# Bias tiles, bias tables and small later-stage loads issued from the weight queue of SyncE instead of from ScalarE, in a two-network transformer

### What is the reference?

```python
def first_block(x, c, ctx, ...):
    for l in range(DEPTH):
        h = modulate(rmsnorm(x, norm1_g[l]), sh1, sc1)
        p = h @ w_in[l]
        y_conv = conv_branch(p[..., :GLU_END], ...)
        y_attn = merge_heads(neighbourhood_attention(q, k, v, k_c, v_c, na_rpb[l])) @ w_na_out[l]
        x = x + g1 * gated_merge(p[..., QKV_END:], y_conv, y_attn, w_out[l])
        h2 = modulate(rmsnorm(x, norm2_g[l]), sh2, sc2)
        x = x + g2 * conv_ffn(h2, w_up[l], ffn_dw[l], ffn_dw_b[l], w_down[l])
...
        s_win = s_win + bias[None].astype(jnp.float32)        # neighbourhood attention, rpb
...
        logits = jnp.einsum('bqhd,bqkhd->bhqk', qb, kg) * scale + bias    # second network
```

### What does the change do?

ScalarE no longer issues the bias pieces (64), the rows for layer 1's biases, the table by distance, its reads into the bias tile of network 2, and the small inputs of network 2. SyncE issues them between slabs, at places counted in slabs, behind waits on the engines that use the old contents. The first load of constants and the rows of layer 0 stay on ScalarE. A small tile (cs) moves, since its old place lies under the bias buffers. In the second layer of network 2 a third part of the bias tile, which nothing reads there, is no longer loaded.

```diff
-        cs = at("cs", [DC, 32], F32, top[0] - 2 * 256 * 4)
+        cs = at("cs", [DC, 32], F32, work + 8192)
...
-            reps = (N_SLABS - start) // 8
-            with sp.Fori(0, reps) as it:
-                for b in range(8):
-                    load(start + b, it)
-            for i in range(start + reps * 8, N_SLABS):
-                load(i)
+            pos = [start]
+            def loads(upto):
+                reps = (upto - pos[0]) // 8
+                if reps > 1:
+                    with sp.Fori(0, reps) as it:
+                        for b in range(8):
+                            load(pos[0] + b, it)
+                    pos[0] += reps * 8
+                while pos[0] < upto:
+                    load(pos[0])
+                    pos[0] += 1
+            def load_bias(layer, h):
+                if h >= 2:
+                    sp.wait_ge(*after("attn_max", (layer, h - 2, 1)))
+                elif layer:
+                    sp.wait_ge(*after("attn_max", (layer - 1, HEADS - 2 + h, 1)))
+                for t in range(2):
+                    for r in range(2):
...
+                        sp.dma_start(biash[...], src).then_inc(*done(f"bias_in{h % 2}", (layer, h, t, r), 16))
+            def load_bias2(layer, r):
+                lo, n, off = ((S1, N1, T2 - 1 - META), (S2, N2, T2 - 1 - META - P), (S0, N0, T2 - 1))[r]
+                sp.dma_start(bias2[:, :, lo:lo + n], ...).then_inc(*done("bias2_in", (layer, r), 16))
+            for layer in range(DEPTH):
+                gate = first["l1", layer] + GLU_SLABS + 2 * QC + QKV_V_SLABS
+                loads(gate)
+                sp.wait_ge(*after(f"rpb_rows{layer}", HEADS - 1))
+                load_bias(layer, 0)
+                loads(gate + 1)
+                load_bias(layer, 1)
+                for h in range(2, HEADS):
+                    loads(gate + 2 * h + 2)
+                    load_bias(layer, h)
+                if layer == 0:
+                    up_slab = gate + 4 * DC
+                    loads(up_slab + 1)
+                    sp.wait_ge(*after("merged", (0, DC - 1)))
...                                                       # oneh (2), relb
+                    for h in range(HEADS):
+                        loads(up_slab + 2 + h)
+                        sp.dma_start(by_offset[1, h], src).then_inc(*done("rpb_rows1", h, 16))
+                    loads(up_slab + 24)
+                    sp.wait_ge(*after("vec_ready", 0))
+                    sp.dma_start(by_distance, ...).then_inc(*done("vec_out", 0, 16))
+                else:
+                    down_slab = first["l2", 0] - FF_C
+                    loads(down_slab + 7)
+                    sp.wait_ge(*after("up_kept", layer))
+                    sp.wait_ge(*after("vec_out", 0))
...                                                       # H (meta), wi_r, lamp, decay0
+                    for r in range(3):
+                        loads(down_slab + 9 + 2 * r)
+                        load_bias2(0, r)
+            front = first["l2", 0]
+            loads(front + 7)
+            sp.wait_ge(*after("fin1", DC - 1))
...                                                       # tab2
+            loads(front + L2_SLABS - FF2_C)
...                                                       # lamp, wi_r of layer 1
+            front = first["l2", 1]
+            loads(front + 8)
+            sp.wait_ge(*after("chunk", (0, "ff2")))
+            for r in range(2):
+                loads(front + 8 + r)
+                load_bias2(1, r)
+            loads(N_SLABS)
...
-                        if n and n + 1 < HEADS:
-                            load_bias(layer, n + 1)
...
-                load_bias(layer, 0)
...
-                load_bias(layer, 1)
...
-                    act.wait_ge(*after("up_kept", layer))
-                    second_network_tables()
...
-                dve.wait_ge(*after("bias2_in", (layer, 2)))
+                dve.wait_ge(*after("bias2_in", (layer, len(tiles2(layer)) - 1)))
```

More of the change, by code:

```diff
@@ new lines, in load_bias @@
+            def load_bias(layer, h):
[5 more added lines that the diff above has]
+                    for r in range(2):
+                        off = ((layer * HEADS + h) * 7 + 3 - (2 * t + r)) * GRID_W * RPB_PAD + GRID_W - 1
+                        src = bass.AP(by_offset.tensor, off, [[RPB_PAD - 1, GRID_W], [GRID_W * RPB_PAD, 4], [1, GRID_W]])
+                        sp.dma_start(biash[r * GRID_W:(r + 1) * GRID_W, h % 2, t, :]
+                                     .rearrange("p (a b) -> p a b", a=4), src)\
+                            .then_inc(*done(f"bias_in{h % 2}", (layer, h, t, r), 16))
@@ new lines, in load_bias2 @@
+            def load_bias2(layer, r):
+                lo, n, off = ((S1, N1, T2 - 1 - META), (S2, N2, T2 - 1 - META - P), (S0, N0, T2 - 1))[r]
+                sp.dma_start(bias2[:, :, lo:lo + n],
+                             bass.AP(by_distance.tensor, off, [[VLEN - 1, P], [P * VLEN, A_HEADS + B_HEADS], [1, n]]))\
+                    .then_inc(*done("bias2_in", (layer, r), 16))
+            for layer in range(DEPTH):
[12 more added lines that the diff above has]
+                    sp.wait_ge(*after("merged", (0, DC - 1)))
+                    tb = A["tables"]
+                    sp.dma_start(oneh[0:32, 0, :], tb[0:32, TAB["onehot"][0]:TAB["onehot"][1]]).then_inc(*done("vec_in", 0, 16))
+                    sp.dma_start(oneh[0:12, 1, :], tb[0:12, TAB["vmask"][0]:TAB["vmask"][1]]).then_inc(*done("vec_in", 1, 16))
+                    sp.dma_start(relb[0:32, :], A["rel_bias"]).then_inc(*done("vec_in", 2, 16))
+                    for h in range(HEADS):
+                        loads(up_slab + 2 + h)
+                        off = ((HEADS + h) * 15 + 4) * RPB_PAD
+                        src = bass.AP(A["rpb"].tensor, off, [[RPB_PAD, 7], [0, GRID_W], [1, RPB_PAD]])
+                        sp.dma_start(by_offset[1, h], src).then_inc(*done("rpb_rows1", h, 16))
+                    loads(up_slab + 24)
+                    sp.wait_ge(*after("vec_ready", 0))
+                    sp.dma_start(by_distance, vec[0:12, :].unsqueeze(1).to_broadcast((12, P, VLEN)))\
+                        .then_inc(*done("vec_out", 0, 16))
+                else:
[3 more added lines that the diff above has]
+                    sp.wait_ge(*after("vec_out", 0))
+                    sp.dma_start(H[:, :, 0:META], A["meta"]).then_inc(*done("meta_in", 0, 16))
+                    sp.dma_start(wi_r[:, :, :], A["wi"][0]).then_inc(*done("wi_in", 0, 16))
+                    sp.dma_start(lamp[:, :], A["lam"][0:1, :].to_broadcast((P, P))).then_inc(*done("lam_in", 0, 16))
+                    sp.dma_start(decay0[0:16, :, :], tb[0:16, TAB["decay0"][0]:TAB["decay0"][1]]
+                                 .rearrange("p (h n) -> p h n", h=4)).then_inc(*done("tab2_in", 0, 16))
+                    for r in range(3):
+                        loads(down_slab + 9 + 2 * r)
+                        load_bias2(0, r)
@@ new lines, in _ @@
+            front = first["l2", 0]
+            loads(front + 7)
+            sp.wait_ge(*after("fin1", DC - 1))
+            sp.dma_start(tab2[:, :], tb[:, TAB["cos2"][0]:TAB["decay1"][1]]).then_inc(*done("tab2_in", 1, 16))
+            loads(front + L2_SLABS - FF2_C)
+            sp.wait_ge(*after("lam_sum", (0, 1)))
+            sp.dma_start(lamp[:, :], A["lam"][1:2, :].to_broadcast((P, P))).then_inc(*done("lam_in", 1, 16))
+            sp.wait_ge(*after("wi_lo", 0))
+            sp.dma_start(wi_r[:, :, :], A["wi"][1]).then_inc(*done("wi_in", 1, 16))
@@ L523, in ada_copy @@
                 copy(ada_part[:, u % 2, :], aux[2 + u % 2][:, :]).then_inc(*done("ada_part_out", u))
[L525 to L533, removed]
             def root(dst, mean, name, key):
@@ L565, in norm_round @@
                         i.then_inc(*(done("norm_hi", (tag, c)) if st == streams_[-1][0] else done("norm_hi_part", (tag, c, st))))
[L567 to L572, removed]
             def network1(layer):
@@ L669, in network1 @@
                 act.wait_ge(*after("glu_out", (layer, CONV_C - 1)))
-                act.wait_ge(*after(f"rpb_rows{layer}", HEADS - 1))
-                load_bias(layer, 0)
                 for q in range(QKV_V_SLABS):
@@ L703, in network1 @@
                 s += DC
[L705 to L710, removed]
                 norm((layer, 2), X, T, lambda c: ("mix_out", (layer, c)), False, s - DC)
@@ L744, in network1 @@
                 s_down = s + 2 * FF_C
[L746 to L753, removed]
                 def down(j, b, it=None):
@@ L774, in network1 @@
                         down(j, j)
[L775 to L778, removed]
                 up_first = nxt[0]
@@ L818, in network2 @@
                     act.wait_ge(*after("meta_in", 0))
[L819 to L822, removed]
                 norm((layer, 3), H, T2, lambda c: ("fin1", c) if layer == 0 else ("ff2_out", (0, c)), layer == 0)
-                if layer == 0:
```

(3 more changed lines are left out.)

### What did one profiled run look like?

One profiled execution on the slowest core, in us unless ns is written; L12 is line 12 of the kernel. 1 busy time (PEld: TensorE's weight loads), 2 busy tenths in 40 slices (PEclk: granted clock), 3 DMA queues, 4 the chain that ended last, 5 costly groups with the idle time before them and its releaser, 6 DMA issues.

```text
span 2359.8 us, 34350 instructions
## 1 busy us (share of the span) xinstructions
PE 2111.7 (89%) x12404; PEld 1761.4 (75%) x12404; DVE 1055.9 (45%) x1940; ACT 914.8 (39%) x1571; POOL 1169.2 (50%) x888
## 2 busy tenths in 40 slices
PE   3799999988999997898889888997799989977997
PEld 1466666667888786776789887774799977647997
DVE  0318787626334325799667423236321043353201
ACT  1322343334333324234456433244354333434542
POOL 0323233343544553545668764530488845315985
PEclk7899999999999998999999888987899989978999
DMA  7787222233532322433345653320265543203563
GB/s 279 265 302 300 72 67 68 62 122 71 148 98 96 91 97 62 130 90 112 117 134 178 202 159 103 107 72 18 82 188 178 177 137 117 72 27 100 189 187 115
DMA packets 117203, 306.14 MB, mean 130 GB/s; under 512 B 31400, under 2 KB 45992, under 8 KB 116836
## 3 DMA queue, kind: packets, MB, share of 16 engines
q1 hardware_dynamic: 78624, 283.15, 36.9%
q10 hardware_dynamic: 38468, 21.44, 4.0%
HBM read 300.15 MB, written 8.06 MB: 131 GB/s over the span
## 4 chain that ended last, share of the span: by engine, by line
issue 53%; POOL 39%; PE 7%; POOLq 1%; DVE 0%; DMA 0%; ACT 0%
POOL w_lo L464 39%; PE bank L977 2%; PE bank L979 2%; PE bank L978 2%; POOLq L460 0%; POOLq L468 0%; DVE rinv L1552 0%; DVE nb L1560 0%; DVE rinv L1565 0%; DMA out_x<-nb 0%; PE bank L1018 0%; DVE H L1552 0%; ACT sq L550 0%; POOLq L464 0%; ACT rinv L537 0%
## 5 line engine op out<-in xcount | busy, mean ns | idle before, releaser
L464 POOL TENSOR_TENSOR w_lo<-raw,w_hi 128x512 fp32r<-128x512 f32 x884 | 1169.0, 1349 | 1169.2 <-ACT w_hi L487 1168.6
L487 ACT ACTIVATE w_hi<-raw 128x1024 fp32r<-128x1024 f32 x442 | 465.8, 1056 | 342.6 <-PE bank L979 245.3
L977 PE MATMUL bank<-h_hi,w_hi 128*128 128x512 f32 (+1 forms) x1216 | 428.3, 352 | 22.8 <-DVE h_lo L1560 18.5
L978 PE MATMUL bank<-h_lo,w_hi 128*128 128x512 f32 (+1 forms) x1216 | 419.6, 345 | 0.0
L979 PE MATMUL bank<-h_hi,w_lo 128*128 128x512 f32 (+1 forms) x1216 | 419.0, 345 | 0.0
L977 PE MATMUL bank<-u_hi,w_hi 128*128 128x272 f32 (+1 forms) x880 | 264.3, 300 | 27.7 <-DVE u_lo L1552 19.5
L977 PEld LDWEIGHTS bank<-h_hi,w_hi 128*128 128x128 f32 x1216 | 233.7, 192 | 68.7 <-issue 37.4
L978 PE MATMUL bank<-u_lo,w_hi 128*128 128x272 f32 (+1 forms) x880 | 260.2, 296 | 0.0
L979 PE MATMUL bank<-u_hi,w_lo 128*128 128x272 f32 (+1 forms) x880 | 259.6, 295 | 0.0
L979 PEld LDWEIGHTS bank<-h_hi,w_lo 128*128 128x128 f32 x1216 | 232.3, 191 | 30.7
L978 PEld LDWEIGHTS bank<-h_lo,w_hi 128*128 128x128 f32 x1216 | 232.5, 191 | 28.1 <-issue 0.2
(11 more groups left out here) (263 smaller groups left out, 3561.2 us busy)
## 6 DMA issues: line engine op xcount, KB each, us to landing
raw<-in_wstream SPq DMA_DIRECT2D x442, 512.0 KB, 3.5
ada_raw<-in_wada SPq DMA_DIRECT2D x96, 512.0 KB, 5.6
biash<-rpb_by_offset ACTq DMA_DIRECT2D x64, 64.0 KB, 2.4
rpb_by_offset<-in_rpb ACTq DMA_DIRECT2D x16, 224.0 KB
bias_by_distance<-vec ACTq DMA_DIRECT2D x1, 3264.0 KB
bias<-bias_by_distance ACTq DMA_DIRECT2D x2, 1632.0 KB, 11.3
X<-in_x_in ACTq DMA_DIRECT2D x1, 2048.0 KB, 11.6
bias<-bias_by_distance ACTq DMA_DIRECT2D x2, 864.0 KB, 8.0
```

What stands on the lines that cost most here:

```text
L464: i = pool.tensor_tensor(w_lo[:, s, part], raw[:, s, part], w_hi[:, s, part].bitcast(F32), ALU.subtract)
L487: act.activation(w_hi[:, s, :], raw[:, s, :], ACT.Copy).then_inc(sem("w_hi_ready"), 1)
L977: pe.matmul(o, hi, a_hi, start=start, stop=False)
L978: pe.matmul(o, hi, a_lo, start=False, stop=False)
```

### How fast was the old version?

| what | value |
|---|---|
| median of 3 runs | 2355.59 us (2355.25 to 2359.49) |
| profiled execution | 2361.57 us, span 2359.8 us |
| TensorE / GpSimd / VectorE / ScalarE busy | 89% / 50% / 45% / 39% of the span |
| mean granted TensorE clock | 0.934 of full speed |
| one bias piece: issue on ScalarE, landing | 637 ns (median of 64), 2.4 us |
| network 1, layer 0: from gate to gate of two neighbouring heads (352.30 to 371.82, 371.82 to 391.34) | 19.52 us with bias issues in it, 19.52 us without |
| network 1, layer 0: ScalarE before w_hi at 488.83, behind 11 issues | 10.46 us idle; no TensorE wait for w_lo between 475 and 545 us |
| VectorE waits for a bias piece, whole run | 4.7 us in 2 waits |
| table of biases by distance written to memory (3264 KB), issued at 569.2 us; next waits of ScalarE for a slab | 5.47 us until 592.9 us, 1.72 us until 596.4 us |

### What was predicted before the run?

The prediction took TensorE, busy 89% of the span, to bound most of the kernel. Gains of 2.7 + 1.5 + 1.5 + 1 = 6.7 us, less 0.7 us for late slabs, left about 6 us: 2349.5 us, range 2340 to 2358.

### Did it help?

Slower: a run takes 0.62% more time than it did.

The kernel after takes 2374.55 us (median of 7 runs, 2357.42 to 2375.92), before 2355.59 us. Its ratio to the kernel before is 1.0062, with a 95% interval of [1.0036, 1.0089]: slower by 14.6 us, 8.5 to 21.0 us by the interval.

What follows compares the result with a forecast made beforehand.

Steps and rivals of the forecast that it cites:

- the price of SyncE's queue: 2.6 MB of network 2's bias reads between slabs, about 9 us at 292 GB/s, nearly all hidden by buffered slabs; 0.7 us off.
- the way to the other side: Slabs queue behind bias reads and table; TensorE dry some 6 us at each, clock falling; about 2362 us; slower: chance 0.11.
- The parts that the prediction counted: Four gains, in layer 1's down projection (2.7 and 1.5 us) and layer 1's heads (1.5 and 1 us): 6.7 us.
- 2.7 us wait for w_lo: Start of layer 1's down projection: TensorE's wait behind ScalarE's issues of network 2's inputs and bias tile, taken as removed.
- 1.5 for the clock: Behind that wait in layer 1's down projection: of about 1.9 us lost to the lower granted clock, most comes back.
- the 2.4 us of waits for pt_x: Layer 1's heads: 11.6 us of issues end in these TensorE waits; 1.5 us counted, VectorE being close to its limit.
- VectorE's 4.7 us of waits for bias pieces: Layer 1's heads: the second head's bias is issued earlier, taking away part of these waits; 1 us counted.
- The eleven issues before the second norm of layer 0: Network 1's layer 0: 10.46 us behind these issues leave no TensorE wait for w_lo, so no gain counted.

### Why was the prediction wrong?

**Main cause of the outcome.** The kernel became slower because the 3264 KB write of the table of biases by distance now stands in SyncE's queue ahead of the weight slabs. The slab behind it landed 46.3 us after its issue, TensorE ran out of rounded weights and waited 15.9 us, and with the clock at 0.50 behind that the stretch lost 18.1 us. With the table alone put back to ScalarE's queue, at its old place, the stretch (slab 72 to slab 80, in the up projection of network 1's first layer) lost nothing and the kernel took 2349.43 us, 0.26% less than before; with the table in SyncE's queue but issued at about the old time, TensorE waited 20.5 us and it took 2373.29 us; with nothing but the table moved in the old kernel it took 2377.59 us. So it is the queue, not the place, and not the other moved loads.

**The step that failed: the price of SyncE's queue.** The prediction took 0.7 us off for slabs that come late. It reckoned with 2.6 MB of bias reads at 292 GB/s, and held that the slabs buffered ahead would cover them. For those reads this was right: in SyncE's queue the reads of 1632 and 864 KB landed in 9.0 and 6.7 us at their first use, and TensorE waited 0.6 us for weights there. The table's write it left out of its sum; it named it only as the way to the other side, priced at some 6 us. Measured, that term was 18.1 us. Two numbers decide it. The slabs held ahead last about 34 us (issue of the late slab at 637 us, TensorE dry at 671 us). By the records of the transfers the table moves for 44.6 us, about 75 GB/s, a quarter of the rate taken for the reads, and the slab behind it landed only after 46.3 us. In ScalarE's queue it was as slow (47.4 us) without harm: slabs issued meanwhile then landed in 19.5 us in the kernel before, inside the 34 us. The trace of before already had the warning, since ScalarE waited 5.47 us for a slab while the table was written, and from 575 to 585 us the rate was 104 to 106 GB/s with slabs and table together.

**How the two queues share.** Side by side, table and slabs both move; in one queue a slab is complete only after the table. The Trainium skill, page "DMA: Bandwidth & Descriptors", section "Queues, rings and completion order", states that each transfer engine takes turns between the queue rows that have work, a packet at a time, and consumes each ring in order. The traces agree: 19.5 us with the table in the other queue, 46.3 us behind it in the same one. The section "Issuing engines are not separate DMA queues" of this page of the Trainium skill says that issuing from several engines "will only save the time on the sequencer". For this transfer that is not so: which engine issues it decides 18 us, and here the measurement decides.

**Why the table is slow.** While it moves with no slab beside it (640 to 650 and 670 to 680 us), the 16 transfer engines show a busy share of 0.69. The Trainium skill, page "DMA: Bandwidth & Descriptors", section "Why a DMA increments its semaphore by 16 and not by 1", states that a transfer runs on the largest number of engines, up to 16, that divides the slowest dimension of both of its sides; here that is 12 of 16, or 0.75, and the share comes near it. The transfers' records agree: four groups of 32 packets of the slabs, a quarter of a slab's 128 packets each, moved between 652 and 668 us, and the rest only from 679 us on, as the table ended at 681.6 us. The number of engines alone does not explain the 44.6 us, since sixteen pieces of the same twelve rows moved in 26 us together; what else slows the whole table stays open.

**What was right in part: the gain.** The parts that the prediction counted summed to 6.7 us. All of the change except the table measured 6.1 us (0.26%, with 0.11% to 0.41% as the interval). That the totals agree is in part luck: the terms came out otherwise, and with the table cut into sixteen pieces in SyncE's queue, where it cost TensorE no wait either, the kernel took 2357.77 us and no gain was seen (ratio 1.0004, 0.9986 to 1.0022). At the start of layer 1's down projection TensorE's 2.7 us wait for w_lo went to under 1 us, as forecast, and the stretch from slab 214 to slab 224 became shorter. First the kernel before, then two traces of the kernel after, and last the old kernel with nothing but the table moved (the clock is the third column from the end):

```profile
1320.87:1358.61 37.74, 31.66 (x215) 31.04 (x215) 8.80 (x15) 12.87 (x18) 26.11 (x22) 0.82 0.74 217
1332.81:1362.33 29.52, 26.11 (x215) 25.69 (x215) 8.79 (x15) 13.21 (x19) 26.62 (x22) 1.00 0.79 241
1337.38:1369.46 32.08, 28.67 (x215) 28.25 (x215) 8.82 (x15) 13.21 (x18) 26.74 (x22) 0.89 0.77 237
1339.79:1375.34 35.55, 29.43 (x216) 28.80 (x215) 8.78 (x15) 12.88 (x18) 24.93 (x21) 0.90 0.78 222
```

That is 5.6 to 8.2 us less where 4.2 us had been counted (2.7 for the wait, 1.5 for the clock), but not all of it belongs to the moved issues: the old issues alone give 37.7 us at a clock of 0.82 and 35.6 us at 0.90. At like clock, 0.89 against 0.90, 3.5 us remain, of which the wait for w_lo is 2.7 us (3.3 us in that trace, 0.6 us after); that the moved issues raise the clock is not shown. In layer 1's heads the 2.4 us of waits for pt_x vanished, and the stretch that holds them (slab 120 to slab 160) took 236.7 to 237.4 us in five of the six traces with the bias pieces on SyncE and 239.5 us in the sixth, against 240.1 and 240.2 us in the two with them on ScalarE; 1.5 us had been counted. VectorE's 4.7 us of waits for bias pieces are gone too. The eleven issues before the second norm of layer 0, called off the path, brought nothing (slab 40 to slab 56 took 110.05 us before, 110.12 us after).

**What stays open.** The change lost 14.6 us by the ratio, 8.5 to 21.0 us; 18.1 less 6.1 gives 12.0 us, inside the interval. Where the gain went with the table in sixteen pieces is not known; the clocks of those runs were lower (0.931 to 0.935, against 0.933 to 0.942 with the table put back). Moving the table alone lost 24.0 us, of which the traced stretch (slab 72 to slab 80) explains 18.3 us.

### What carries over to other kernels?

Before moving a transfer into the queue that feeds the critical engine, take its own duration and not only its issue time, and compare it with how long the buffered tiles last: here a landing after 46 us against 34 us. A long, slow transfer belongs in a queue of its own, or is cut into pieces short against that lead, one behind each tile; sixteen pieces of 204 KB removed TensorE's wait where one of 3264 KB cost 18 us, though that kernel as a whole was no faster than the one before. Small issues that block an engine which rounds or copies for the critical one are worth moving, but count only those behind which the critical engine waits.

### What did the runs show of the hardware that was not expected?

Cut by rows, so that each piece of 272 KB was read from one partition, the table took about 10 us a piece, some 28 GB/s, and SyncE stood in the issue for most of it; the whole table, read from twelve partitions, moved at about 75 GB/s. Pieces of 204 KB over the same twelve partitions, one behind each slab, had issues of 0.4 us and moved within 1.3 to 2.0 us each, some 130 GB/s. In the records of the transfers one packet of 2,176 bytes took 1.18 us in pieces by rows, 0.33 us in the whole table and 0.09 us in the pieces of 204 KB (medians). Why short pieces with pauses between them go faster was not tried.

The granted clock of network 2's attention differs from run to run of the same kernel: 0.88 and 0.88 in two stretches (slab 256 to 276 and 360 to 380) of one execution, 0.80 and 0.82 in the other, worth 15.7 us with the same work. Two single traces can differ by as much as the change that is judged.
